# Attention: diagonal matrices on ScalarE, pair reductions over two columns on VectorE

### What is the reference?

```python
def mla_attention(q_nope, q_rope, k_nope, k_rope, v):      # 8 heads
    ...
    logits = logits.astype(jnp.float32) * scale
    causal = (s0 + jnp.arange(Q_BLOCK))[:, None] >= jnp.arange(s1)[None, :]
    probs = jax.nn.softmax(jnp.where(causal, logits, NEG_INF), axis=-1).astype(v.dtype)
    outs.append(jnp.einsum('bhqk,bkhd->bqhd', probs, v[:, :s1]))
```

### What was edited?

ScalarE makes the diagonal matrix as identity matrix times a scale of one column, in the same step of the loop as before, behind the exponentials and the transposes' high halves and ahead of the keys' high halves. VectorE combines a pair's two columns with a reduction over two adjacent columns in place of an elementwise operation on two single columns.

```diff
@@ -816,6 +816,18 @@
                     act.activation(prob[:, g % 3, :], ps[:, b:b + 2, :].rearrange("p a t -> p (a t)"), ACT.Exp,
                                    bias=ntop[:, n:n + 1], scale=SCALE, accum_out=rs[:, g:g + 1]).then_inc(exp_done, 1)
 
+                def spread(g):
+
+                    h, s, _, last = half_of(g)
+                    if not last:
+                        return
+                    n = 2 * h + s
+                    act.wait_ge(rinv_done, n + 1)
+                    if n >= 2:
+                        act.wait_ge(pv_done, last_use[n - 2])
+                    act.activation(diag[:, n % 2, :], k.ident[:, :], ACT.Identity, scale=rinv[:, n:n + 1])\
+                        .then_inc(diag_done, 1)
+
                 def out_high(g):
 
                     h, s, _, last = half_of(g)
@@ -864,6 +876,8 @@
                         aux_high(("t", g - LAG, 1))
                     if g < HALVES and g % 3 == 2:
                         exponential(g)
+                    if 1 <= g <= HALVES:
+                        spread(g - 1)
                     for what in expansions[g]:
                         aux_high(what)
                         if what == ("k", PAIRS - 1, 3):
@@ -1023,7 +1037,7 @@
                     row = top[:, g:g + 1]
                     dve.wait_ge(top_step, 4 * h + 1 + 2 * s)
                     if s:
-                        dve.tensor_tensor(btop[:, h:h + 1], top[:, g - 1:g], row, ALU.max).then_inc(top_step, 1)
+                        dve.reduce_max(btop[:, h:h + 1], top[:, g - 1:g + 1], AX_X).then_inc(top_step, 1)
                         dve.wait_ge(top_step, 4 * h + 4)
                         row = btop[:, h:h + 1]
                     n = 2 * h + s
@@ -1038,22 +1052,10 @@
                     row = rs[:, g:g + 1]
                     dve.wait_ge(exp_done, g + 1)
                     if s:
-                        dve.tensor_tensor(bsum[:, h:h + 1], rs[:, g - 1:g], row, ALU.add).then_inc(sum_step, 1)
+                        dve.reduce_sum(bsum[:, h:h + 1], rs[:, g - 1:g + 1], AX_X).then_inc(sum_step, 1)
                         dve.wait_ge(sum_step, h + 1)
                         row = bsum[:, h:h + 1]
                     dve.reciprocal(rinv[:, n:n + 1], row).then_inc(rinv_done, 1)
-
-                def spread(g):
-
-                    h, s, _, last = half_of(g)
-                    if not last:
-                        return
-                    n = 2 * h + s
-                    dve.wait_ge(rinv_done, n + 1)
-                    if n >= 2:
-                        dve.wait_ge(pv_done, last_use[n - 2])
-                    dve.tensor_scalar(diag[:, n % 2, :], k.ident[:, :], rinv[:, n:n + 1], None, ALU.mult)\
-                        .then_inc(diag_done, 1)
 
                 def out_low(g):
 
@@ -1113,8 +1115,6 @@
                         aux_low(("t", g - LAG, 1))
                     if g < HALVES:
                         inverse(g)
-                    if 1 <= g <= HALVES:
-                        spread(g - 1)
 
 
 def mix(nc, w, k, places, out):
```

### What did one profiled run look like?

How to read it: one execution, slowest core, us unless ns; L and a number is a source line. 1 busy time by engine, 2 the same in 40 slices (tenths; PEclk the granted TensorE clock), 3 DMA queues, 4 the chain that set the end, 5 groups by cost and what they waited for, 6 DMA issues and landing times.

```text
span 708.5 us, 10827 instructions; the slowest of 8 cores (692.2 to 708.5 us)
## 1 busy us (share of the span) xinstructions
PE 608.6 (86%) x4074; PEld 566.5 (80%) x4074; DVE 392.8 (55%) x696; ACT 354.8 (50%) x611; POOL 404.2 (57%) x282
## 2 busy tenths in 40 slices
PE   0458998988679797886999999696999999999994
PEld 0338997977567676774999999696999999999993
DVE  3568978656388888774599948775121121110003
ACT  3257868446255465767534455345434344434441
POOL 0013866300588745215678857475787877787771
PEclk9977999999699999996899999786888888899997
DMA  7973732012233313200759542394565645555621
GB/s 218 287 229 126 225 111 68 8 41 78 75 105 98 96 46 102 77 0 1 244 172 297 195 152 100 114 283 168 182 203 194 224 149 179 149 165 159 180 63 60
DMA packets 34404, 99.67 MB, mean 141 GB/s; under 512 B 3904, under 2 KB 4928, under 8 KB 33856
## 3 DMA queue, kind: packets, MB, share of 16 engines
q1 hardware_dynamic: 32432, 95.22, 42.7%
q10 hardware_dynamic: 1920, 3.76, 1.6%
HBM read 97.33 MB, written 1.64 MB: 140 GB/s over the span
## 4 chain that ended last, share of the span: by engine, by line
PE 36%; DVE 13%; issue 1%; ACT 1%; DMA 1%; DVEq 0%; SPq 0%; ACTq 0%
PE ps L1381 35%; DVE ps L1512 6%; DVE ps L1570 2%; PE ps L1367 1%; DVE kept_attn_attn L1517 1%; DMA kept_rest_raw<-in_w_glu 1%; DVE mix_over_hb L1566 0%; DVE mix_final_final L1632 0%; DVE kept_a L1519 0%; DVE mix_gate L1595 0%; DVE ps L1508 0%; DVE mix_nrm L1584 0%; DVE mix_nrm L1627 0%; DVE mix_h_h L1590 0%; DVE mix_u L1490 0%
## 5 line engine op out<-in xcount | busy, mean ns | idle before, releaser
L1262 POOL TENSOR_TENSOR kept_ring_wt<-kept_rest_raw,kept_ring_wt 128x1024 fp32r<-128x1024 f32 (+1 forms) x47 | 112.2, 2389 | 45.2 <-ACT kept_ring_wt L1278 45.0
L1381 PE MATMUL ps<-mix_h_h,kept_ring_wt 128*128 128x256 f32 x792 | 109.1, 306 | 5.7 <-DVE mix_h_h L1590 5.7
L1381 PEld LDWEIGHTS ps<-mix_h_h,kept_ring_wt 128*128 128x128 f32 x792 | 107.8, 221 | 6.5 <-issue 5.5
L1262 POOL TENSOR_TENSOR kept_ring_wt<-kept_ring_raw,kept_ring_wt 128x1024 fp32r<-128x1024 f32 (+1 forms) x32 | 76.5, 2393 | 25.7 <-ACT kept_ring_wt L1278 25.7
L1278 ACT ACTIVATE kept_ring_wt<-kept_rest_raw 128x1024 fp32r<-128x1024 f32 (+1 forms) x47 | 48.9, 1041 | 77.4 <-PE ps L1381 69.3
L250 POOL TENSOR_TENSOR latents_xs<-latents_xraw,latents_xs 128x1024 fp32r<-128x1024 f32 x16 | 38.5, 2410 | 74.0 <-ACT latents_xs L320 73.8
L1612 DVE TENSOR_TENSOR ps<-ps,mix_over_act_out 128x256 f32<-128x256 f32 x22 | 9.5, 432 | 114.3 <-PE ps L1381 114.3
L1381 PE MATMUL ps<-kept_own_h,kept_ring_wt 128*128 128x256 f32 (+1 forms) x432 | 59.5, 300 | 2.0 <-PEq L731 2.0
L1381 PEld LDWEIGHTS ps<-kept_own_h,kept_ring_wt 128*128 128x128 f32 x432 | 58.7, 196 | 2.2 <-issue 2.2
L434 PE MATMUL ps<-latents_wlat,latents_xs 128*128 128x288 f32 x384 | 58.5, 302 | 1.8 <-DVE latents_wlat L610 1.8
L1278 ACT ACTIVATE kept_ring_wt<-kept_ring_raw 128x1024 fp32r<-128x1024 f32 (+1 forms) x32 | 33.5, 1046 | 48.5 <-PE ps L1381 45.5
(11 more groups left out here) (220 smaller groups left out, 1292.5 us busy)
## 6 DMA issues: line engine op xcount, KB each, us to landing
kept_rest_raw<-in_w_gu SPq DMA_DIRECT2D x26, 512.0 KB, 4.3
kept_ring_raw<-in_w_gu SPq DMA_DIRECT2D x18, 512.0 KB, 4.3
latents_keys_wada<-in_w_ada SPq DMA_DIRECT2D x16, 512.0 KB, 8.1
latents_xraw<-in_x SPq DMA_DIRECT2D x16, 512.0 KB, 3.4
attend_ada_wada<-in_w_ada SPq DMA_DIRECT2D x32, 256.0 KB, 2.8
mix_wada_wada<-in_w_ada SPq DMA_DIRECT2D x16, 512.0 KB, 6.0
kept_rest_raw<-in_w_gate SPq DMA_DIRECT2D x10, 512.0 KB, 4.5
kept_rest_raw<-in_w_down SPq DMA_DIRECT2D x9, 512.0 KB, 4.0
```

The costliest lines, as they stand in the source:

```text
L1262: pool.tensor_tensor(wt[j % WT][:, 1, 0:tiles], raw[j % RAW][:, 0:tiles], wt[j % WT][:, 0, 0:tiles].bitcast(F32), ALU.subtract).then_inc(w ...
L1381: ins = pe.matmul(out_, wt[j % WT][:, s, f], moving(n, m), start=(first and n == 0 and s == m == 0), stop=(last and n == len(tiles) - 1 an ...
```

### How long did it take before?

| what | value |
| --- | --- |
| time, median of 3 runs (range) | 714.49 us (710.23 to 719.97) |
| the profiled execution | 710.28 us, span of its slowest core 708.5 us |
| spans of the 8 cores | 692.2 to 708.5 us |
| attention's 24 halves | about 186 to 334 us of the span |
| busy in 210 to 235 us: TensorE, VectorE, ScalarE, GpSimd | 21.69, 21.77, 13.48, 20.72 us of 25 |
| granted TensorE clock, 210 to 310 us and 310 to 334 us | 1.00 and 0.72 of full speed |
| L1055 on VectorE, 16 times: shortest, median, longest | 257, 422, 2276 ns |
| table loads of ScalarE at L816 | 2, of 1283 ns |

### What did the forecast say?

VectorE was taken as the attention's fullest engine, with TensorE waiting for it. Of 14.5 us off VectorE, 14/24 or 8.5 us would be on the path, taken as 6 us: 708 us, range 700 to 715.

### Faster or slower?

Run time went down by 0.74%.

The changed kernel took 706.51 us (median of 23 runs) beside 713.43 us (23 runs) before. The ratio is 0.9926, 95% interval 0.9898 to 0.9955: about 5.3 us less (0.0074 of 713.43), within the 2% band.

What follows compares the result with a forecast made beforehand.

Steps and rivals of the forecast that it cites:

- the 2% band: Whole kernel: a time within 2% of the kernel before, given a chance of 0.91.
- Where VectorE sets the pace: Attention loop: TensorE waits for VectorE, 11.4 us ahead of key expansions and 8.1 us ahead of value products.
- What leaves VectorE: Attention: diagonals 9.9 us, pair sums 3.9 and maxima 3.3 leave VectorE, reductions return 2.6: 14.5 us less.
- the discount: Attention loop: 14 of 24 maxima start late, so 8.5 of 14.5 us is on the path, cut to 6 us.
- the backlog: VectorE's late end-of-step work delaying the next row maximum; once gone, scores set the pace, so 6 us, not 8.5.
- ScalarE's side: Attention: ScalarE gains 16 operations of at most 0.38 us, some 6 us, while idling over 40% of the time.
- The feared slower kernel: Attention: ScalarE's 16 operations delay key copies TensorE's banks need, giving 720 us; slower by over 2% had chance 0.03.
- a place in the loop itself: Attention: pair maxima, 3.3 us at a mean of 418 ns, lie in the loop from scores to next scores.

### Why was the prediction right on the time, and where it was wrong?

The forecast was 6 us less, 708 us; measured were 706.51 us and a ratio of 0.9926 (0.9898 to 0.9955), 5.3 us less. The stretch below is the time from the first row maximum to the last, median of the 8 cores, one profiled execution each: 131.45 us before, 125.15 us after.

**Main cause.** VectorE paces the attention, and more than half of the time that its diagonals and pair operations took was waiting for GpSimd; the change takes these operations out of that wait. Left alone, a diagonal takes about 260 ns and a pair operation about 155; in the kernel before, the 32 of them took 10.25 + 2.9 + 3.6 = 16.75 us per core (medians of 8 cores) where 16 x 0.26 + 16 x 0.155 = 6.6 us would do, so 10.1 us were waiting. With 56 of GpSimd's operations in that stage cut to one column, the same 32 took 6.3 + 2.3 + 1.2 = 9.8 us; nearly all that was left of the waiting was one diagonal of 2.27 us and two pair maxima of 0.78 and 0.69 us (core 2), which ended just behind GpSimd operations that were left in.

That this time sets the pace shows when the stretch is put beside VectorE's busy time in it (medians of 8 cores, overlapping records counted once):

| kernel | VectorE busy in the stretch, us | stretch, us |
| --- | --- | --- |
| before | 103.9 | 131.45 |
| pair reductions alone | 101.8 | 129.75 |
| diagonals on ScalarE alone | 97.5 | 128.75 |
| before, GpSimd nearly quiet | 95.7 | 124.85 |
| the change | 95.3 | 125.15 |
| the change, GpSimd nearly quiet | 91.9 | 123.4 |

Taking GpSimd's work away from the kernel before and making the change leave VectorE almost equally busy and give almost the same stretch. A microsecond off VectorE was worth 0.7 to 0.8 us of the stretch in both, and with the pair reductions alone. It was worth 0.4 with the diagonals alone moved, and 0.4 for the change beside a nearly quiet GpSimd, which brought 1.45 us of the stretch where it brought 6.3 beside a busy one, and 2.6 us of device time where it brought 5.3. So half or more of the gain needs a busy GpSimd. How much of that is waiting that left VectorE, and how much a VectorE that holds TensorE up less once GpSimd is quiet, no run separates.

The trace shows the wait directly: a sum of two single columns began under a GpSimd operation, took 1.12 us and ended 20 ns behind it, while a reduction over two columns took 0.15 us in the middle of one. The Trainium skill, SBUF — State Buffer, section "Who interferes with whom", has the rule: VectorE's second pair of SBUF ports is GpSimd's pair, and whichever of the two engines comes first holds it for its whole instruction, while the other waits. By the same section of the Trainium skill this concerns VectorE operations with two SBUF inputs beside a GpSimd operation that reads SBUF, and those in a mode that uses both ports, which a tile times a column can enter, while a reduction never contends on this chip. The traces agree: in the kernel after, the pair maximum as a reduction took 154 to 157 ns in every one of its executions on all 8 cores.

**Where VectorE sets the pace: right.** The forecast read the loop as scores, row maximum, low half of the keys, next expansion. TensorE's waits for VectorE in the attention, summed over the four kinds on the profiled core, went from 11.4 + 8.1 + 1.8 + 1.4 = 22.7 us to 7.0 + 6.7 + 0.8 + 1.4 = 15.9 us, 6.8 us less, while the stretch of those two cores fell from 131.5 to 123.9 us. The median of the 8 cores fell less, from 20.6 to 16.3 us.

**What leaves VectorE: right in gross, short of what comes back.** The forecast took 17.1 us off, put 2.6 back and had 14.5 us; over the 8 cores it was 16.75 less 2.4 (reductions of 155 and 149 ns), 14.35 us. But 3.45 us came back as waiting elsewhere: the four additions to the modulation vector went from 0.8 to 3.4 us, and the additions of the value products' halves from 7.2 to 8.05. Both have two SBUF inputs. On every core one addition to the modulation vector now waits for the large GpSimd operation that a diagonal waited for before. The forecast saw that the operations were long and did not ask what made them so, and so had no term for this.

**The step that failed: the discount.** The forecast put 14/24 of the 14.5 us, 8.5 us, on the path, because about 14 of the 24 maxima start late, and cut it to 6 us because the backlog would clear and the scores set the pace. The backlog did not clear: the number of maxima that wait for TensorE went from 10 to 11 (medians of 8 cores), so 13 still start late. What stood in its place, as far as the rows go, is the time that came back: 14.35 - 3.45 = 10.9 us net, and 14/24 of it is 6.4 us, beside 6.3 measured. This sum is an estimate from those rows, and its closeness is luck: with the diagonals alone moved the net was 8.5 us, 14/24 of it is 5.0, and the stretch fell by 2.7. So the share of late maxima is not a price, and the forecast's 6 us came close partly because a discount for the wrong reason stood where the returned waits should have been. No run took those waits away alone.

**ScalarE's side: right in substance, its price a little low.** The forecast had at most 0.38 us a diagonal, and slack for it; it was 0.402 us, with 0.2 us of waiting in all, and the two table loads of the stage stayed two. With each diagonal made twice, 6.4 us more at the same place, the stretch stayed at 124.95 us beside 125.15. The feared slower kernel, 720 us through delayed key copies, has no support.

**The two parts.** With the diagonals alone moved the kernel took 697.34 us beside 702.15 (ratio 0.9940), with the pair reductions alone 701.50 (ratio 0.9972). The forecast gave the pair maxima a place in the loop itself; the reductions took 2.1 us off VectorE and 1.7 us off the stretch, about the price that the whole change had, so that place earned them no visible premium. What one microsecond of diagonals is worth stays open: by time their part is 4.2 us, by the stretch 2.7, and the cores of that run spread from 124.6 to 131.4 us.

### What carries over to other kernels?

When a VectorE operation's mean is far above its shortest, look in the timeline at what GpSimd runs over it: an end just behind a GpSimd operation's end is a wait, and it is priced by GpSimd's operation, not by the operand (1.12 us for one column here). Two adjacent columns combine by a reduction with one input at 155 ns beside a busy GpSimd; an elementwise operation on them took 363 and 449 ns in the mean (maxima and sums, medians of 8 cores). When such waits go, count what the remaining two-input operations will meet in their new places before the sum is made: here 3.45 of 14.35 us came back.

### What was not expected?

- ScalarE is slower than an undisturbed VectorE at the diagonal (402 ns against 257), but steady: 392 to 407 ns over all 8 cores, where VectorE took 257 to 2276 ns on one core. The move gains although the operation costs more.
- Removing an operation can leave its wait to another: the four 128x4 additions of the modulation vector rose from a mean of 174 ns to 836 on the profiled cores, with GpSimd's operations as long as before.
- GpSimd's own operations did not feel the removal: its 128x512 additions have a median of 1283 ns before and 1284 after.
